# Other PSUM banks for the memory stages, a split memory pair, and the causal mask in the bias rows

## The edit

The stages km, wo, vm, xq and xo take banks 5 and 4 in turn instead of 4 and 5 (vl keeps bank 2, up keeps 4, 5, 6, 7). The last memory pair, vl, computes its first tile before the scores of x and its second behind them; before, both came behind. The causal mask, added in PSUM by a bf16 matmul with the identity, is added by GpSimd to the last 128 columns of each head's bias rows; VectorE then waits for GpSimd's semaphore instead of the DMA's.

```diff
@@ pair_bank
-    return 4 + m % 2
+    return 4 + (m + (name in ("km", "wo", "vm", "xq", "xo"))) % 2
@@ pe_scores
-                                   start=True, stop=(kind != "fox" or not last))
-                    if last and kind != "fox":
+                                   start=True, stop=True)
+                    if last:
                         mm.then_inc(s_ready, 1)
-            if kind == "fox":
-                for u in units:
-                    c0 = score_col(u) + n
-                    pe.matmul(PS[:, c0 - P:c0], IDB[:, :], CMB[:, :], start=False, stop=True).then_inc(s_ready, 1)
@@ dve_rowmax
                 if kind == "fox":
-                    dve.wait_ge(mb_fox[v % MB_RING], 16 * (v // MB_RING + 1))
+                    dve.wait_ge(rows_ready, v + 1)
                 else:
-                    dve.wait_ge(ca_ready, v - HEADS + 1)
+                    dve.wait_ge(rows_ready, v + 1)
@@ GpSimd, constants
-            pool.memset(IDB[:, :], 0.0)
-            pool.memset(CMB[:, :], 0.0)
+            pool.memset(CM[:, :], 0.0)
...
-            pool.affine_select(out=IDB[:, :], ...)
-            pool.affine_select(out=CMB[:, :], ...).then_inc(consts, 1)
+            pool.affine_select(out=CM[:, :], ...).then_inc(consts, 1)
@@ GpSimd, attention
+            def causal_rows(v):
+                b = v % MB_RING
+                pool.wait_ge(mb_fox[b], 16 * (v // MB_RING + 1))
+                pool.tensor_tensor(MB[b][:, S - P:S], MB[b][:, S - P:S], CM[:, :], ALU.add).then_inc(rows_ready, 1)
...
             for v in range(MB_RING):
                 rows(v)
+            for v in range(2):
+                causal_rows(v)
             for i in range(HEADS):
                 pool_halo_cols(pool, i)
+                if 2 * i + 2 < HEADS:
+                    for v in range(2 * i + 2, 2 * i + 4):
+                        causal_rows(v)
                 for v in range(2 * i + MB_RING, min(2 * i + MB_RING + 2, 2 * HEADS)):
                     rows(v)
@@ TensorE, cross-attention
-            pe.wait_ge(*emptied(PAIR0["xq"] + 3))
-            for u in range(XH_HEADS + 1):
-                pe_x_scores(pe, u)
-            memory_pair(PAIR0["vl"])
+            def x_scores(pe):
+                pe.wait_ge(*emptied(PAIR0["xq"] + 3))
+                for u in range(XH_HEADS + 1):
+                    pe_x_scores(pe, u)
+            memory_pair(PAIR0["vl"], x_scores)
```

More of the change, by code:

```diff
@@ L301, in hybrid_layer @@
         IDN, ONES = at("IDN", 184, P), at("ONES", 184.5, P)
-        IDB, CMB = at("IDB", 185, P, BF16), at("CMB", 185.25, P, BF16)
+        CM = at("CM", 185, P)
         BC, WARM = at("BC", 185.5, 52), at("WARM", 185.71875, 1)
@@ L416, in hybrid_layer @@
         glu_sig = sem("glu_sigmoid")
-        masks_in, halo_in, halo_ready, ca_ready = (sem("chunk_masks_loaded"), sem("halo_bias_loaded"),
-                                                   sem("halo_bias_ready"), sem("ca_bias_ready"))
+        masks_in, halo_in, halo_ready, rows_ready = (sem("chunk_masks_loaded"), sem("halo_bias_loaded"),
+                                                   sem("halo_bias_ready"), sem("bias_rows_ready"))
         mb_fox = [sem(f"fox_rows{b}") for b in range(MB_RING)]
@@ L1385, in _ @@
                                base=0, pattern=[[-1, P]], channel_multiplier=1)
-            pool.affine_select(out=IDB[:, :], in_=IDB[:, :], compare_op=ALU.not_equal, fill=1.0,
-                               base=0, pattern=[[-1, P]], channel_multiplier=1)
-            pool.affine_select(out=CMB[:, :], in_=CMB[:, :], compare_op=ALU.is_ge, fill=NEG,
+            pool.affine_select(out=CM[:, :], in_=CM[:, :], compare_op=ALU.is_ge, fill=NEG,
                                base=0, pattern=[[-1, P]], channel_multiplier=1).then_inc(consts, 1)
@@ L1472, in mask_rows @@
                 pool.wait_ge(mb_ca[b], 16 * ((v - HEADS) // MB_RING + 1))
-                pool.tensor_tensor(MB[b][:, 0:CAQ], MB[b][:, 0:CAQ], CAM[:, :], ALU.add).then_inc(ca_ready, 1)
+                pool.tensor_tensor(MB[b][:, 0:CAQ], MB[b][:, 0:CAQ], CAM[:, :], ALU.add).then_inc(rows_ready, 1)
             for v in range(MB_RING):
                 rows(v)
+            for v in range(2):
+                causal_rows(v)
             for i in range(HEADS):
                 pool_halo_cols(pool, i)
+                if 2 * i + 2 < HEADS:
+                    for v in range(2 * i + 2, 2 * i + 4):
+                        causal_rows(v)
                 for v in range(2 * i + MB_RING, min(2 * i + MB_RING + 2, 2 * HEADS)):
@@ L1761, in memory_pair @@
                     if f and between:
-                        between(pe, 0, OWN)
+                        between(pe)
                     fs = slice(f * P, (f + 1) * P)
@@ L1779, in _ @@
             for j, m in enumerate(STAGE_PAIRS["vm"]):
-                memory_pair(m, (pe_mean, pe_variance, None)[j])
+                memory_pair(m, (lambda pe: pe_mean(pe, 0, OWN), lambda pe: pe_variance(pe, 0, OWN), None)[j])
             for m in STAGE_PAIRS["xq"]:
                 pe_pair(pe, m, xf, lambda i: (lns[0]["scaled"], 4) if i else (lns[0]["scaled0"], 1))
-            pe.wait_ge(*emptied(PAIR0["xq"] + 3))
-            for u in range(XH_HEADS + 1):
-                pe_x_scores(pe, u)
-            memory_pair(PAIR0["vl"])
+            def x_scores(pe):
[3 more added lines that the diff above has]
+            memory_pair(PAIR0["vl"], x_scores)
             for u in range(XH_HEADS + 1):
```

## What the kernel has to compute

```python
def _forgetting_attention(q, k, v, f_logit):            # "Fox", 8 heads of 64
    cum = jnp.cumsum(log_sigmoid(f_logit), axis=1)
    ...
        s = q @ k * scale + cum[:, :, q0:q1, None] - cum[:, :, None, :q1]
        causal = jnp.arange(q0, q1)[:, None] >= jnp.arange(q1)[None, :]
        p = softmax(where(causal, s, NEG_INF)); outs.append(p @ v)

h = merged(fox, s5, chunk) @ w_o                         # stages foxo, cao, wo
x = layer_norm(DN_ALPHA * x + h)
q = x @ wq                                               # stage xq
k, v = split(mem @ wkv)                                  # stages km, vm, vl ("memory pairs")
h = (softmax(q @ k.T * scale) @ v) @ wo                  # stage xo
x = layer_norm(DN_ALPHA * x + h)
a, g = split(x @ w_up)                                   # stage up
```

## Baseline

| | |
|---|---|
| median of 3 runs | 591.24 us (591.0 to 619.84) |
| the profiled execution's own time | 591.23 us |
| its span, slowest core | 589.4 us (cores 586.9 to 589.4) |
| PE busy, all of the span | 577.0 us, 98% |
| DVE, ACT, POOL busy | 327.2, 203.2, 117.8 us |
| chain that ended last | PE 82%, DVE 6%, POOL 5%, issue 2% |
| L855, the masking matmuls, two of each Fox step | 0.28 or 0.29 us busy per step |
| L1473, GpSimd adds a mask of 640 columns | 1534/1539/2516 ns min/median/max |
| L1464, loads of the Fox bias rows | x8, 512.0 KB, 15.3 us to landing |

### One profiled run, no edit

One profiled execution on the slowest core, in us unless ns is written; L12 is line 12 of the kernel. 1 busy time (PEld: TensorE's weight loads), 2 busy tenths in 40 slices (PEclk: granted clock), 3 DMA queues, 4 the chain that ended last, 5 costly groups with the idle time before them and its releaser, 6 DMA issues.

```text
span 589.4 us, 11830 instructions; the slowest of 8 cores (586.9 to 589.4 us)
## 1 busy us (share of the span) xinstructions
PE 577.0 (98%) x4903; PEld 545.7 (93%) x4903; DVE 327.2 (56%) x849; ACT 203.2 (34%) x408; POOL 117.8 (20%) x233
## 2 busy tenths in 40 slices
PE   8999999999999999999999999999999999999995
PEld 8989888899999999978888989999999999999995
DVE  2689793577588860034542535453513277545894
ACT  3527223212122211235542635250424163114670
POOL 2289200000155656103220620000101000000000
PEclk9999999999999999999999999999999999999999
DMA  7942212020211324799995965999684999989101
GB/s 215 236 107 91 71 72 71 2 73 1 73 29 45 107 83 166 216 310 313 316 344 191 285 210 175 296 341 337 211 291 143 221 341 364 337 296 296 68 2 37
DMA packets 19830, 108.82 MB, mean 185 GB/s; under 512 B 3376, under 2 KB 4944, under 8 KB 8768
## 3 DMA queue, kind: packets, MB, share of 16 engines
q1 hardware_dynamic: 15296, 96.81, 49.8%
q0 software_dynamic: 3616, 10.93, 7.0%
q10 hardware_dynamic: 864, 0.32, 0.2%
HBM read 107.49 MB, written 0.56 MB: 183 GB/s over the span
## 4 chain that ended last, share of the span: by engine, by line
PE 82%; DVE 6%; POOL 5%; issue 2%; DMA 2%; SPq 1%; ACT 1%; DVEq 0%; POOLq 0%
PE PS L539 32%; PE PS L622 12%; PE PS L1771 8%; PE PS L630 8%; PE PS L1236 5%; PE PS L556 2%; PE PS L848 2%; PE PS L862 2%; DVE YG L752 2%; DMA RAW<-in_w_slots 2%; PE PS L593 2%; PE PS L910 1%; PE PS L575 1%; PE PS L669 1%; POOL HHX L796 1%
## 5 line engine op out<-in xcount | busy, mean ns | idle before, releaser
L622 PE MATMUL PS<-WH,XH 128*128 128x256 f32 x280 | 79.5, 284 | 0.0
L539 PE MATMUL PS<-XF,RAW 128*128 128x130 f32 (+1 forms) x704 | 79.0, 275 | 0.0
L539 PEld LDWEIGHTS PS<-XF,RAW 128*128 128x128 f32 x704 | 78.9, 191 | 0.0
L622 PE MATMUL PS<-WL,XH 128*128 128x256 f32 x280 | 78.5, 280 | 0.0
L622 PE MATMUL PS<-WH,XL 128*128 128x256 f32 x280 | 78.5, 280 | 0.0
L539 PE MATMUL PS<-XRES,RAW 128*128 128x130 f32 x512 | 60.0, 276 | 0.0
L539 PEld LDWEIGHTS PS<-XRES,RAW 128*128 128x128 f32 x512 | 58.3, 190 | 1.2 <-issue 1.0
L622 PEld LDWEIGHTS PS<-WH,XH 128*128 128x128 f32 x280 | 52.7, 188 | 1.6 <-issue 0.6
L622 PEld LDWEIGHTS PS<-WL,XH 128*128 128x128 f32 x280 | 52.7, 188 | 0.0
L622 PEld LDWEIGHTS PS<-WH,XL 128*128 128x128 f32 x280 | 52.7, 188 | 0.0
L630 PE MATMUL PS<-XH,WH 128*128 128x512 f32 (+1 forms) x128 | 46.7, 365 | 0.0
(11 more groups left out here) (382 smaller groups left out, 1248.0 us busy)
## 6 DMA issues: line engine op xcount, KB each, us to landing
RAW<-in_w_slots SPq DMA_DIRECT2D x86, 1024.0 KB, 8.0
XRAW<-in_xT SPq DMA_DIRECT2D x8, 513.0 KB, 8.5
MB<-cum_scratch POOLq DMA_DIRECT2D x8, 512.0 KB, 15.3
MB<-in_rel POOLq DMA_DIRECT2D x8, 320.0 KB, 6.7
RAW<-in_w_slots SPq DMA_DIRECT2D x8, 128.0 KB, 10.2
RAW<-in_w_slots SPq DMA_DIRECT2D x2, 512.0 KB, 13.6
MRAW<-in_memT POOLq DMA_DIRECT2D x1, 1024.0 KB, 17.9
XRES<-in_x_own POOLq DMA_DIRECT2D x1, 520.0 KB, 9.0
```

What stands on the lines that cost most here:

```text
L539: mm = pe.matmul(dst[:, f, t], w[:, c0:c0 + P], x[:, k, t], start=(k == 0), stop=(k == nk - 1))
L622: mm = pe.matmul(dst[:, 0:256], x_[:, k, p0:p0 + P], w_(q)[:, w], start=(k == 0 and x_ is xh and w_ is wh), stop=(k == KD - 1 and x_ is xl))
```

## Forecast, written ahead of the run

TensorE's queue was taken to set the time from 250 to 480 us. 591.24 - 0.9 - 0.56 - 0.45 + 0.5 = 589.8, with a few tenths for the loads 590.0 us; range 588.9 to 591.7.

## On the chip

Run time stayed within half a per cent, down by 0.24%.

| | before | after |
|---|---|---|
| median | 591.63 us (591.0 to 619.84, 10 runs) | 590.45 us (588.79 to 657.13, 10 runs) |
| ratio, 95% interval | | 0.9976 [0.9966, 0.9986] |
| slowest core's span | 589.4 us | 587.9 us |
| PE busy | 577.0 us | 576.9 us |
| POOL busy | 117.8 us | 120.2 us |

The change made the kernel 0.24% faster, some 1.4 us, more than the measurement is uncertain and far less than 2%. The ratio and its interval leave out disturbed runs, such as those at 619.84 and 657.13 us.

A forecast was written before the change was run, and what follows sets the result against it.

The forecast's parts named there:

- a few tenths kept for the loads: Allowance for later bias-row loads of heads 6 and 7, raising the forecast from 589.8 to 590.0 us.
- two bank terms: Waits for VectorE to empty bank 4: 0.56 us removed before the first memory pair, about 0.5 us added before `up`.
- Masking matmuls: Two masking matmuls per Fox step cost 0.22 us of chain; removing them over four steps gives 0.9 us.
- First memory pair: Its 0.56 us gap is a wait for VectorE to empty bank 4, shared with the last `cao` pair; the new order ends it.
- Scores of x: Half the 5.75 us memory pair fills TensorE's wait for QX before these scores: 0.45 us less, no new gap behind.
- First `up` pair: It now shares bank 4 with the last `xo` pair, so a wait of about 0.5 us is added.
- Loads of the bias rows: Loads of heads 6 and 7 leave near 282.3, land near 295 and 298.5, wanted from 298.8; a few tenths may be lost.
- 2 us late, 2 us slower: Case where the bias-row load is delayed by 2 us: the kernel takes 592 us.
- a landing as late as 27.2 us: Case where head 7's load takes 27.2 us: lands near 310, TensorE stands some 10 us, kernel takes 600 us.
- The addition itself: GpSimd's masking of 128 columns per head, a fifth of its 1.54 us for 640: about 0.3 us, off the path.

## Review

### Why the prediction held, and which of its steps was off

The kernel went from 591.63 to 590.45 us, ratio 0.9976 [0.9966, 0.9986]. The main cause is that TensorE, which sets the end in this part of the kernel, had 0.82 us of masking matmuls taken out of its queue and 0.55 us less around the scores of x, where it used to stop for ScalarE. The bank order was worth nothing as a whole: it took 0.80 us off at one boundary and put 0.81 us on at another. The forecast was 590.0 us, in a range from 588.9 to 591.7, from a sum of 1.4 us less, before a few tenths kept for the loads; the sum held, while its two bank terms were mis-sized in opposite directions, and that they cancelled was luck.

- **Masking matmuls, forecast 0.9 us less.** The Fox steps took 0.82 us less. With the mask alone moved to GpSimd the kernel's ratio was 0.9986 [0.9973, 0.9999], 0.8 us. Reading what the two matmuls of a step take in the chain (0.22 us) was enough for three of the four steps, where they stand between two groups of matmuls that both wait for nothing; in the first step, where the chain runs through VectorE, their removal gave some 0.18 us. What a repeated one costs is another question: with each issued nine times the kernel took 3.3 us more and not 7.0, 0.056 us for each one added.
- **First memory pair, forecast 0.56 us less.** The gap had no named releaser in the profile and was put down to a bank shared with the last `cao` pair. That was right: in the kernel before, VectorE emptied that bank from 369.62 to 370.05 us and TensorE went on at 370.15, and with the bank order changed alone the gap went. But the stretch shrank by 0.80 us. The forecast took the recorded gap for the cost. Without a stop the first memory matmul starts 0.25 us ahead of the recorded end of the last one, and this overlap came back too.
- **Scores of x, forecast 0.45 us less.** It was 0.55. The wait for QX, the query that ScalarE makes from the last `xq` pair, went, and the first score matmul now starts 0.07 us ahead of the recorded end of the half pair. The second half of the pair was long enough: no gap opened ahead of the transposes, and with the split alone the stretch took the same 10.38 us.
- **First `up` pair, forecast 0.5 us more.** This is the step that was furthest off. It cost 0.81 us. The first `up` matmul waits for VectorE and starts 0.58 us behind the recorded end of the last `xo` one, where it started 0.16 us ahead of it before; another 0.06 us came in the first `up` tile and the mean behind it (2.29 us from start to end, against 2.23). With `xo` put back on its old banks in the changed kernel the stretch was 16.39 instead of 17.20 us, and the kernel stood at 0.9955 [0.9943, 0.9968] of the one before. The forecast priced both bank waits by the gap alone and left out the overlap; the two errors, 0.24 and 0.3 us, cancelled because one wait went and one came.
- **Loads of the bias rows, forecast a few tenths or, at the worst, 10 us.** They cost nothing that the traces show. The loads for heads 6 and 7 left later, as forecast (at 281.3 us against 278.6, where 282.3 was expected), but head 7's rows were ready and masked at 296.5, where 299.4 was early enough: VectorE takes the row of head 7 1.4 us behind that of head 6. It is close: 1.25 us were left on the tightest core of the changed kernel, and with the mask alone moved, head 7's rows came 1.11 us late on one core of eight. That made the attention steps of that core only 0.09 us longer. The forecast took the whole delay of a row as a cost (2 us late, 2 us slower), which was too high for a delay of this size. The case of a landing as late as 27.2 us did not come for these two: that figure belongs to four loads issued together at 237 us, which landed one after the other (in the changed kernel their rows were masked from 250.2, 255.4, 259.4 and 264.8 us on). The addition itself took 0.45 us and not the 0.3 forecast, off the path.

What is not shown: that the split pair alone shortens the whole kernel. With only the last memory pair put around the scores of x the ratio was 0.9999 [0.9984, 1.0013], and only its stretch of the trace says 0.55 us.

### What to carry to other kernels

Where stages take buffers in turn, a changed parity moves every boundary of the run, also the one with the stage behind it. Write down the bank of the last pair before and the first pair after each group that is shifted: here one conflict was removed and the same one made, 100 us later, and leaving a single stage out of the shift kept the gain. Price a stop of a full TensorE queue from start to start of the matmuls, or by the stretch up to the next common point, and not by the gap: what follows without a stop starts before the recorded end of what came before, here by 0.07 to 0.25 us, and a stop loses that as well. And where the effects are tenths of a microsecond in 590, compare stretches of the chain between the same instructions, on every core: where no new wait came up they repeated to 0.02 us, while ratios of whole runs here were uncertain by 0.5 to 0.9 us.

### What the runs showed of the hardware

- Stops of TensorE recorded as 0.56 and 0.58 us cost 0.80 and 0.81 us. Behind the first, the matmuls took as long as without it (23.27 and 23.28 us from the first start to the end of the four pairs); the difference is that without a stop the first one started 0.25 us before the recorded end of the last one. At the second this overlap was 0.16 us, and the 0.06 us that is left was not taken apart. The granted clock was 1.00 in both stretches, before and after.
- Two bf16 masking matmuls of 128 columns between fp32 ones took 0.22 us, eighteen 1.11 us: 0.11 us once, and 0.056 us each. What the 0.11 us is was not taken apart. Taking the two away gave back all of the 0.22 where TensorE went straight on, and some 0.18 where the chain went on through VectorE.
- GpSimd added 128x128 fp32 in 0.45 us, where a fifth of its 1.54 us for 640 columns would be 0.31. An estimate from these two is 2.1 ns per column and 0.18 us that does not go with the columns; additions of 576 and 1024 columns in the same kernels (1.40 and 2.39 us) fit it within 0.04 us.
